# Per-layer embedding products moved from the router's tail to the last two stages, in a single-core hybrid decoder step

### What is the reference?

```python
h = h + hier_moe(rmsnorm(h))                     # 32 experts, two for each token
h = h + sigmoid(rmsnorm(h) @ ple_gate_w) * (p @ ple_proj)   # p: T x 256, ple_proj: 256 x 1024
y = rmsnorm_final(h)
```

### Which lines change?

`embed(6)`, `embed(7)` and `embed(8)` leave the tail of the router. The product of tile 8 (`embed_last`) is made behind the last down product of the experts, into bank 7. Those of tiles 6 and 7 are made in `finish`, in the place of the seven warming products, and ScalarE copies them around its first squares. Since the first copies of the operands are overwritten by expert 3's weights, `ple_proj` and the last 320 columns of `pT` are loaded a second time, into the free end of `w01`, between the loads of the gate weight; the gate weight's last two pieces now also wait behind one more down product. The waits that counted nine products count six.

```diff
+LATE = 768
+        late_pp = g.w01[:, KD * D:KD * D + 2 * D].rearrange("p (k n) -> p k n", k=2)
+        late_pT = g.w01[:, KD * D + 2 * D:KD * D + 2 * D + 2 * (T - LATE)].rearrange("p (k t) -> p k t", k=2)
...
-                sp.wait_ge(s["p_done"], TT)
+                sp.wait_ge(s["p_done"], LATE // 128)
                 sp.wait_ge(s["ordered"], 2)
                 load_expert(sp, g, weights[3], 3, w_in[3], wd_in[3])
...
                 for k in range(KD):
                     if k == WSIZE // D:
                         sp.wait_ge(s["up"], turn_of(IN_TURN[NE - 3]) + 1)
+                        sp.dma_start(late_pp, g.d_pproj.rearrange("(k p) n -> p k n", p=128)).then_inc(s["p_in"], 16)
+                        sp.wait_ge(s["down"], turn_of(IN_TURN[NE - 3]) + 1)
+                        sp.dma_start(late_pT, g.d_pT.rearrange("(k p) n -> p k n", p=128)[:, :, LATE:T]).then_inc(s["p_in"], 16)
                     sp.dma_start(g.wp[:, k, :], g.d_pgate[128 * k:128 * k + 128, :]).then_inc(g.wp_in[k], 16)
...
+                def embed_last():
+                    pe.wait_ge(s["p_in"], 64)
+                    for k in range(2):
+                        for i in range(2):
+                            mm = pe.matmul(bank[7][TS * i:TS * i + TS, :], late_pT[:, k, S - LATE:T - LATE], late_pp[:, k, 512 * i:512 * i + 512],
+                                           start=(k == 0), stop=(k == 1))
                     mm.then_inc(s["p_done"], 1)
...
                 rank()
-                embed(6)
                 find()
-                embed(7)
-                embed(8)
                 gather_turn(0)
...
                 down(NU - 1)
+                embed_last()
...
                 act.activation(dl, dl, ACT.Exp).then_inc(s["exped"], 1)
-                for t in range(6, TT):
-                    embed_out(t)
...
                 result(NU - 1)
+                act.wait_ge(s["p_done"], LATE // 128 + 1)
+                for i in range(2):
+                    act.activation(ple_p[0:TS, TT - 1, 512 * i:512 * i + 512], bank[7][TS * i:TS * i + TS, :], ACT.Copy)
```

and in `finish`:

```diff
-                for _ in range(WARM):
-                    pe.matmul(bank[7][:, :], g.ident[:, :], g.ple_p[:, 0, 0:512], start=True, stop=True)
+                def embed(n):
+                    for i in range(2):
+                        for k in range(2):
+                            mm = pe.matmul(bank[4 + 2 * n + i][:, :], g.late_pT[:, k, 128 * n:128 * n + 128], g.late_pp[:, k, 512 * i:512 * i + 512],
+                                           start=(k == 0), stop=(k == 1))
+                    mm.then_inc(embedded, 1)
+
+                embed(0)
+                embed(1)
                 turn(0)
                 for p, t in enumerate(ORDER):
                     pe.wait_ge(evac, p + 1)
+                    if p < 2:
+                        pe.wait_ge(embed_read, p + 1)
...
+                def embed_out(n):
+                    act.wait_ge(embedded, n + 1)
+                    for i in range(2):
+                        end = act.activation(g.ple_p[:, LATE // 128 + n, 512 * i:512 * i + 512], bank[4 + 2 * n + i][:, :], ACT.Copy)
+                    end.then_inc(embed_read, 1)
+
+                embed_out(0)
                 square(0)
                 square(1)
+                embed_out(1)
```

More of the change, by code:

```diff
@@ L2142, in feed_forward @@
         ple_p = g.ple_p
+        late_pp = g.w01[:, KD * D:KD * D + 2 * D].rearrange("p (k n) -> p k n", k=2)
+        late_pT = g.w01[:, KD * D + 2 * D:KD * D + 2 * D + 2 * (T - LATE)].rearrange("p (k t) -> p k t", k=2)
+        g.late_pp, g.late_pT = late_pp, late_pT
         s = g.sems["feed_forward"]
@@ L2259, in embed @@
                         pe.wait_ge(s["p_out"], t - 1)
-                    if t < TT - 1:
-                        for i in range(2):
[L2262 to L2267, removed]
+                    for i in range(2):
+                        for k in range(2):
+                            mm = pe.matmul(bank[b + i][:, :], pT[:, k, 128 * t:128 * t + 128], pp[:, k, 512 * i:512 * i + 512], start=(k == 0), stop=(k == 1))
+                    mm.then_inc(s["p_done"], 1)
+                def embed_last():
+                    pe.wait_ge(s["p_in"], 64)
+                    for k in range(2):
+                        for i in range(2):
+                            mm = pe.matmul(bank[7][TS * i:TS * i + TS, :], late_pT[:, k, S - LATE:T - LATE], late_pp[:, k, 512 * i:512 * i + 512],
+                                           start=(k == 0), stop=(k == 1))
                     mm.then_inc(s["p_done"], 1)
@@ L2329, in down @@
                     else:
-                        pe.wait_ge(s["p_out"], TT)
+                        pe.wait_ge(s["p_out"], LATE // 128)
                     for c in range(2):
@@ L2384, in embed_out @@
                     for i in range(2):
-                        b = 2 * (t % 2)
-                        made = bank[b + i][:, :] if t < TT - 1 else bank[b][TS * i:TS * i + TS, :]
+                        made = bank[2 * (t % 2) + i][:, :]
                         last = act.activation(ple_p[0:r, t, 512 * i:512 * i + 512], made, ACT.Copy)
@@ L2815, in later_passes @@
                 one_pass(p)
-WARM = 7
 def finish(nc, g):
@@ L2833, in finish @@
         rstd, ss, sq, rout = (sb(n, [128, TT]) for n in ("frstd", "fss", "fsq", "frout"))
-        gain_in, combined, squared, meaned, rooted, normed, turned, evac, gates, sigd, updated, y_squared, y_meaned, y_rooted, y_ready, outs = (
+        gain_in, combined, squared, meaned, rooted, normed, turned, evac, gates, sigd, updated, y_squared, y_meaned, y_rooted, y_ready, outs, embedded, embed_read = (
             sem(n) for n in NAMES["finish"][:-4])
@@ L3110 @@
     later_passes="tok_in zero_in scat idx_in x_in turned xev up silu h down yev stored w0 w1 rows combined y0 y1",
-    finish="gain_in combined squared meaned rooted normed turned evac gates sigd updated y_squared y_meaned y_rooted y_ready outs y0 y1 y2 y3")
+    finish="gain_in combined squared meaned rooted normed turned evac gates sigd updated y_squared y_meaned y_rooted y_ready outs embedded embed_read y0 y1 y2 y3")
 NAMES = {stage: names.split() for stage, names in NAMES.items()}
```

### Where does the old version spend its time?

How to read it: one execution, slowest core, us unless ns; L and a number is a source line. 1 busy time by engine, 2 the same in 40 slices (tenths; PEclk the granted TensorE clock), 3 DMA queues, 4 the chain that set the end, 5 groups by cost and what they waited for, 6 DMA issues and landing times. The chain is left out here.

```text
span 1534.3 us, 31639 instructions
## 1 busy us (share of the span) xinstructions
PE 1470.8 (96%) x13452; PEld 988.6 (64%) x13452; DVE 640.8 (42%) x1489; ACT 457.4 (30%) x971; POOL 54.8 (4%) x57
## 2 busy tenths in 40 slices
PE   7999999999999998999999999999999999997998
PEld 4566675676776576676777645556867777663443
DVE  5565456455543344353534432236441111103654
ACT  3524346246333323040422411122111111112444
POOL 0000000000000000000000000001001001003110
PEclk9999999999999999999999999999999999998999
DMA  6100101101101355243454580144999999995221
GB/s 212 32 30 2 43 19 59 35 13 46 51 19 60 132 202 232 66 180 152 180 189 172 182 315 28 42 168 149 391 346 378 371 378 378 373 396 168 96 84 48
DMA packets 58881, 246.18 MB, mean 160 GB/s; under 512 B 8544, under 2 KB 19312, under 8 KB 48880
## 3 DMA queue, kind: packets, MB, share of 16 engines
q1 hardware_dynamic: 48192, 207.73, 36.4%
q0 software_dynamic: 6176, 22.02, 4.5%
q10 hardware_dynamic: 4368, 14.36, 2.4%
HBM read 209.87 MB, written 29.76 MB: 156 GB/s over the span
## 5 line engine op out<-in xcount | busy, mean ns | idle before, releaser
L536 PE MATMUL banks<-h,w 128*128 128x352 f32 (+1 forms) x528 | 173.9, 476 | 0.0
L536 PEld LDWEIGHTS banks<-h,w 128*128 128x128 f32 x528 | 96.1, 190 | 54.3 <-issue 2.6
L2312 PEld LDWEIGHTS banks<-cache,we 128*128 128x128 f32 x1088 | 123.4, 192 | 11.8 <-issue 7.2
L2312 PE MATMUL banks<-cache,we 128*128 128x96 f32 (+1 forms) x1088 | 124.7, 276 | 3.4 <-DVE cache L2650 3.4
L2650 DVE COPY cache<-banks 128x512 f32<-128x512 f32 (+1 forms) x54 | 31.6, 627 | 219.4 <-PE banks L2291 219.1
L2955 PE MATMUL banks<-we,unT 128*128 128x512 f32 x256 | 111.6, 593 | 1.4 <-DVE unT L2889 1.4
L2234 PE MATMUL banks<-cache,mixed 128*128 128x512 f32 x256 | 111.5, 594 | 1.0 <-PEq L1613 1.0
L1675 PE MATMUL banks<-h,w 128*128 128x352 f32 (+1 forms) x288 | 88.4, 469 | 0.0
L2955 PEld LDWEIGHTS banks<-we,unT 128*128 128x128 f32 x256 | 48.0, 190 | 59.3 <-issue 57.7
L2234 PEld LDWEIGHTS banks<-cache,mixed 128*128 128x128 f32 x256 | 48.1, 190 | 58.5 <-issue 58.5
L2334 PE MATMUL banks<-we,gated 128*96 128x512 f32 (+2 forms) x192 | 79.5, 595 | 0.0
(11 more groups left out here) (459 smaller groups left out, 2473.0 us busy)
## 6 DMA issues: line engine op xcount, KB each, us to landing
we<-in_weg SPq DMA_DIRECT2D x24, 1024.0 KB, 16.1
we<-in_weu SPq DMA_DIRECT2D x24, 1024.0 KB, 19.6
we<-in_wed SPq DMA_DIRECT2D x24, 1024.0 KB, 21.1
cache<-in_vcj SPq DMA_DIRECT2D x4, 5120.0 KB, 15.9
cache<-in_kcj SPq DMA_DIRECT2D x3, 5120.0 KB, 15.7
cache<-in_weg SPq DMA_DIRECT2D x8, 1024.0 KB, 15.7
cache<-in_weu SPq DMA_DIRECT2D x8, 1024.0 KB, 19.2
cache<-in_wed SPq DMA_DIRECT2D x8, 1024.0 KB, 19.8
```

The lines of the kernel that those rows point to most:

```text
L536: mm = pe.matmul(out[:, 0:w], w3[:, KIND[q], kd, :], g.uT[:, kd, a:a + w], start=(kd == 0), stop=(kd == KD - 1))
L2312: mm = pe.matmul(bank[6 + u % 2][:, 128 * (2 * a + f):128 * (2 * a + f) + CAPS[e]], weights[load_of[e] % NW][a][:, k, 128 * f:128 * f + 12 ...
```

### What were the times without the change?

| what | us |
|---|---|
| median of three executions (lowest, highest) | 1534.71 (1530.81, 1536.42) |
| the profiled execution: its own time | 1536.29 |
| its span in the trace | 1534.3 |
| embed(6), embed(7): eight matmul instructions each, at full clock | about 3.5 |
| embed(8): eight matmul instructions | 1.94 |
| gathers of L2202, from issue to landing, least / median / longest | 4.1 / 8.8 / 10.6 |
| `placed` raised the second time (end of L2554) | 1048.84 |
| last down product of the experts ends | about 1382 |
| first squares of `finish` on ScalarE (L2973) start | 1396.12 |
| TensorE's share of the span | 96% |

### Faster or slower?

About level: a run takes 0.47% more time than it did.

| | us |
|---|---|
| before, median of five executions (lowest, highest) | 1534.71 (1530.81, 1536.42) |
| after, median of five executions (lowest, highest) | 1542.28 (1540.17, 1548.54) |
| ratio after / before, 95% interval | 1.0047 [1.0028, 1.0066] |
| span of the profiled execution, before and after | 1534.3, 1546.6 |

The change costs about 7.6 us. Three of the five executions of the kernel before are those given ahead of the change.

What follows compares the result with a forecast made beforehand. TensorE was taken to bound the experts and last stage, a chain of lists, gather and transposes the experts' start. There -1.8 + 1.5 + 3 = +2.7 us, plus 0 to 1 us at the other end: 1537.5 us, 1532.5 to 1542.5.

Steps and rivals of the forecast that it cites:

- the main mechanism: Experts' start: without the embedding products TensorE idles around `find`, its clock falls, and products on the chain run slowly.
- the removed work lay off the path: Router's tail: of about 8.9 us of products leaving TensorE's queue, little lies on the chain of lists, gather, first transposes.
- at most 1.8 us come back: First gather: issued at 1052.24, rows there at 1056.3, transposes until now at 1058.15; gain at most 1.8 us.
- a delay of the lists of 1.5 us: Token lists (`find`): their second half runs at 1.2 GHz after idle time, +1.5 us.
- the least landing time of 4.1 us: First gather: rows taken to land 4.1 us after issue, so at 1056.3.
- the first transposes and half of the first up products run slowly, for 3 us: First expert's start: first transposes and half of the first up products at 1.2 GHz, +3 us.
- the other end costs 0 to 1 us: Experts' end and last stage: tile 8's product overlaps the last store, two others replace the warming; 0 to 1 us.
- the later turns keep their pace: Experts after the first turn: no change in their time.
- The slower case: Clock low through the whole first turn and again the first gate products: about 1544 us; slower by over 0.5%: 0.10.

### Why was the prediction right?

The forecast was 1537.5 us, within 1532.5 to 1542.5, and no change beyond 0.5%. The time came out at 1542.28 us, ratio 1.0047 [1.0028, 1.0066]: slower, as forecast, and just inside both bounds, but 4.8 us above the point. A loss of 2.8 us was forecast, and 7.6 were measured. That it stayed within the bounds, by 0.2 us and by 0.03 percentage points, is partly luck. The direction and the main mechanism held; three of the terms did not.

**The main cause of the loss is TensorE's clock at the experts' start.** The change takes away three embedding products: one ahead of the token lists, made while VectorE ranked the tokens, and two behind them, made while the first rows were gathered. Without them TensorE idles 2.9 us ahead of the lists and 5.85 us behind them; the granted clock reads 0.60 over the lists and 0.50 over the gap and the first transposes, which is the lower level of 1.2 GHz. From the last counting product to the second expert's transposes it takes 29.14 us instead of 24.55.

The product ahead of the lists held the clock up through them: with that gap alone filled again they ran at 1.00 (4.10 us). The two behind the lists did not hold it. In the kernel before it fell as well, to 0.50 from about 1051.5 to 1054.9 us, right behind the lists and without any idle time. But those slow microseconds passed over embedding products that nobody waited for, and the clock was at 1.00 again when the transposes began. In the changed kernel it was low from about 1047.8 to 1068.3 us, over the lists, the transposes and the first up products, all of them on the path.

Two runs show it from both sides. The changed kernel with unread products in the old places took 24.55 us there again and 1.0003 [0.9985, 1.0021] of the kernel before. The kernel before, with the three products simply left out, took 27.58 us there and 1.0043 [1.0028, 1.0058] in all, slower with 8.9 us less to do; in its profiled execution 3.0 us of that are this stretch, and another 2.5 us are slow products in the last stage. With the gap ahead of the lists filled and the one behind them empty, transposes and up products were still slow (1.97 and 10.05 us), and the ratio was 1.0041 [1.0025, 1.0058].

The Trainium skill describes this in "TensorE: Matmul & The Clock Gate", section "HAM oscillation — how this bites in real kernels": TensorE, left waiting for a transfer, is throttled, and the next tile starts cold. The trace agrees for the end of the wait: 5.85 us of waiting for the gather, then transposes of 1.97 instead of 1.16 us. It doesn't for the fall itself, which came before that wait here, 1.3 us into the lists, and without any wait in the kernel before.

**That the removed work lay off the path** was right: the experts' start hangs on lists, gather and transposes, and the queue got 8.9 us shorter for nothing. That at most 1.8 us come back was right as a bound only. The sum then booked the whole 1.8 us as a gain beside a delay of the lists of 1.5 us, a net gain of 0.3 us at the first transposes. The lists ended 2.2 us late (1053.33 instead of 1051.14), since all of their second half and some of the first ran slowly; the second half of 4.10 us alone, at half the clock, is 2.05 us more and not 1.5. The transposes started 4.75 us after the gather's issue, not after the least landing time of 4.1 us. So they began 1.0 us later than before, not 0.3 us earlier: 1.3 us of the miss.

**That the first transposes and half of the first up products run slowly, for 3 us,** was right: they took 0.8 and 2.7 us more, 3.5 us together. The size came close partly by luck: half of the up products' 7.41 us at half the clock, with the transposes' 0.8, would be 4.5 us more, and some 40% of them ran slowly. Together with the late start that makes the 4.6 us, against 2.7 forecast. Other executions had the clock back sooner: two further kernels with both gaps, different from the changed one only at the tail, took 27.4 and 27.6 us for the same stretch.

**That the other end costs 0 to 1 us** was wrong; it cost 3.0 us. Two terms failed.
- The instructions were miscounted. The forecast gave the two products of tiles 6 and 7 eight instructions together, with the first copy near 1395.5; each product is eight, as the table of the profile before has it. (Four instructions of 0.86 us from 1390.53 on would also end near 1394.0 and not 1395.5; and 14 times 0.43 us is 6.0, not 6.1, which changes nothing.) The first one alone took 6.2 us, mostly at the lower clock, so its copy started 6.2 us after TensorE did and held the squares until 1.5 us behind the combined rows. With the squares put first they followed at once, and the first transposes came 1.0 us sooner after the stage's start; the total didn't show it.
- The late loads were left out of the sum. Between the last down product's copy and the last stage's first transfer the changed kernel takes 6.9 us instead of 5.3. The loads bring 1.3 MB more, the last two pieces of the gate weight are issued only some 5 us ahead of the last store, and the DMA engines move 412 GB/s from 1384 to 1391.2 us and 414 from 1393 to 1395. With tile 8 alone moved and the same loads the store landed after 4.0 us instead of 2.7, and the boundary took 6.6 us; without any late load 5.3 us. Loading pT last made it worse: pT landed after 8.1 us instead of 5.1, tile 8's product waited 3.8 us, the boundary grew to 9.9 us and the ratio was 1.0056 [1.0034, 1.0078]. The Trainium skill, "DMA: Bandwidth & Descriptors", section "Issuing engines are not separate DMA queues", says that transfers of all issuing engines run on the same 16 and interleave; the store, issued by ScalarE, behaves so beside the loads of SyncE (4.0 instead of 2.7 us).

**That the later turns keep their pace** is not borne out in full. The profiled execution lost 4.7 us among the experts, with a dip of the clock at 1136 us and a longer wait for weights with slow products behind it. At the first of these places TensorE waits 2.4 us for VectorE in all eight profiled kernels. The clock fell behind that wait in four of the five whose gap behind the token lists is empty, for 3 to 4 us, and in none of the other three. With one execution of each that is a hint that the emptied start costs something later too; it was not tested, and the dip behind the wait for weights stands in the kernel before as well.

**The slower case,** a clock that stays low through the whole first turn and again through the first gate products, 1544 us, did not occur in the profiled execution of the changed kernel: the first up products were slow only in part, and the last stage from its first transposes on took 134.5 us against 134.4. Its reason, eight products in the place of fourteen, rests on the same miscount: sixteen instructions stand there.

**How well the parts add up.** The parts at the two ends, 4.6 at the experts' start and 3.0 at the tail, make 7.6 us, and the medians differ by 7.6. That closeness is partly luck. The lists' part varies from 2.9 to 4.6 us between executions, and the five executions of the kernel before have a median of 1534.71 us where 27 and 19 later ones have 1536.47 and 1536.26; beside the 27, the changed kernel with only the squares put first is 5.7 us slower. The changed kernel with the unread products kept the longer tail while its ratio was 1.0003 +- 0.0018. The tail's 3 us are read from the traces; no comparison of medians confirms them.

### What carries over to other kernels?

Before moving work away from a stretch in which TensorE waits for others, ask what the clock will read when the wait ends. Work that looks like filler may hold the clock up, or be where a low clock passes unnoticed; without it the products on the path pay (3.0 to 4.6 us here). In a queue that waits for a transfer, count as gain only the difference between the old start and the landing, and add to the landing what the slower clock does to the products ahead of it. A load added near a stage's end can delay the store that the next stage waits for (1.3 to 1.6 us here), even when part of the loaded data is wanted later.

### What was not expected?

- The clock fell to 0.50 in the kernel before too, right behind the 36 small products of the token lists, though TensorE was never idle there. With tile 8 alone moved it read 1.00 over the same lists and the product behind them, and fell only at about 1057.4 us. What decides between the two stays open.
- Fourteen warming instructions did not always hold the clock through the last stage's start. In two of the three kernels with them the first sixteen gate instructions took 8.7 and 8.8 us instead of 7.1, and the stage 136.1 and 137.0 us from its first transposes instead of 134.4. In all five kernels in which sixteen embedding instructions stood there it took 134.5 us. Three and five executions are too few to call it a rule.
- The same transfer of pT took 4.6 to 6.7 us from issue to landing in the five kernels that load it ahead of the last gate pieces, and 8.1 us in the one that loads it behind them.
